# A recurrent and attention block on 8 cores: identity matmuls at the start, GpSimd subtracts for two units, three temporary weight places, a new order of units

## The edit

- 44 matmuls of the identity with itself are issued on TensorE before the token transposes, as soon as the constants are there.
- The first two units are cast in four pieces of 512 columns by ScalarE, and GpSimd, not VectorE, subtracts each piece; TensorE waits for pieces of those two units.
- Three raw places are added, each over a part of SBUF for as long as it is not otherwise used: one (R + 12) up to the first index step, two (R + 42, R + 50) from the last scan step to the first and the third pt_out step. Loads of the mask, and pt_out, wait for the places to be given back. The mask is loaded at the first index step rather than at the start.
- PLAN is reordered; the branch projections (br) have their own token "b" and come some units later. The last ga and gb units come before the last scores step.

```diff
--- before.py
+++ after.py
@@ -50,21 +50,22 @@
 
 OPEN_BANKS, PU_BANKS, TURN_BESIDE = (0, 1, 2, 6), (2, 6, 7), (4, 7)
 PU_RING = 8
+WARM = 44
 DIRECT = ("k", "v")
 K_BANKS = (0, 1, 2)
 SCORE_BANKS = (6, 7)
 PLAN = (
-    "ik0 o ik_out:0 rx0 o2 rx_out:0 rx1 rx_out:1 o split:0 o2 bd0 rx2 gates:0 gated:0 o lru_scan:0 o",
-    "rx_out:2 rx3 o lru_out:0 o rx_out:3 o split:1 o2 bd1 rx4 gated:1 gates:1 rx_out:4 lru_scan:1 o2 rx5",
-    "rx_out:5 o2 split:2 index:0 o index:1 o bd2 rx6 gates:2 gated:2 o lru_out:1 o index:2 lru_scan:2",
-    "rx_out:6 rx7 rx_out:7 index:3 index:4 o lru_out:2 split:3 o index:5 index:6 bd3 gates:3 gated:3",
-    "index:7 o lru_scan:3 o2 k0 k_out:0 o2 index_sum: o2 k_out:1 topk:0 k1 o topk:1 topk:2 o topk:3",
-    "topk:4 topk:5 o topk:6 scores:0 lru_out:3 topk:7 o2 k_out:2 o topk:8 k2 o2 k_out:3 topk:9 k3 topk:10",
-    "topk:11 o topk:12 o2 topk:13 scores:1 o topk:14 topk:15 o select: o k_out:4 bias:0 k4 o expo:0",
-    "norm:0 o k5 o bias:1 o4 expo:1 k_out:5 pt_out:0 norm:1 pt:0 o3 scores:2 pt_out:1 pt:1 o k_out:6 k6",
-    "bias:2 k7 expo:2 norm:2 k_out:7 o2 pt:2 scores:3 pt_out:2 o expo:3 bias:3 norm:3 o pt:3 pt_out:3 o2",
-    "xu0 o v1.0 xu1 o v0.0 v1.1 o v0.1 xu2 o xu3 v0.2 v0.3 yb_out:0 v1.2 yb_out:1 v1.3 ba0.0 ba0.1 ba1.0",
-    "ba2.0 ba3.0 ba1.1 ba2.1 ba3.1",
+    "ik0 o2 ik_out:0 o rx0 rx1 rx_out:0 rx_out:1 o split:0 o2 bd0 rx2 gated:0 gates:0 o2 lru_scan:0",
+    "rx_out:2 rx3 rx_out:3 o2 lru_out:0 split:1 o3 bd1 rx4 gated:1 gates:1 o2 lru_scan:1 rx_out:4 o rx5",
+    "rx_out:5 o split:2 index:0 o index:1 o index:2 o bd2 gated:2 gates:2 rx6 lru_out:1 o2 rx_out:6",
+    "index:3 lru_scan:2 rx7 rx_out:7 o lru_out:2 index:4 index:5 o split:3 index:6 index:7 o bd3 gated:3",
+    "gates:3 index_sum: o lru_scan:3 k0 topk:0 o k_out:0 o k_out:1 topk:1 topk:2 k1 topk:3 o topk:4 o2",
+    "topk:5 scores:0 o topk:6 topk:7 o2 k2 topk:8 lru_out:3 o k_out:2 topk:9 o2 k_out:3 topk:10 topk:11",
+    "k3 topk:12 o2 topk:13 topk:14 topk:15 o scores:1 o select: o bias:0 o2 k4 bias:1 o expo:0 o k_out:4",
+    "o norm:0 o expo:1 k5 o2 pt:0 k_out:5 o pt_out:0 o2 norm:1 scores:2 o pt_out:1 pt:1 k6 o k7 k_out:6",
+    "bias:2 expo:2 norm:2 o k_out:7 o pt:2 scores:3 b pt_out:2 expo:3 bias:3 norm:3 b pt:3 b pt_out:3 b",
+    "xu0 b b v1.0 xu1 v1.1 v0.0 xu2 b v0.1 v0.2 b xu3 v1.2 yb_out:0 v0.3 yb_out:1 v1.3 ba0.0 ba2.0 ba0.1",
+    "ba3.0 ba1.0 ba1.1 ba2.1 ba3.1",
 )
 
 
@@ -112,7 +113,8 @@
 
     own = blocks((("rg", 1), ("iq", 1))) + [("iq", 1, 0), ("iq", 1, 1), ("iq", 1, 2), ("iw", 0, 0), ("iq", 1, 3)]
     own += [("rg", 1, part) for part in range(4)]
-    own += blocks((("q", 2), ("ga", 4), ("gb", 4), ("br", 4)))
+    own += blocks((("q", 2), ("ga", 4), ("gb", 4)))
+    branch = blocks((("br", 4),))
 
     for token in " ".join(PLAN).split():
         name = token.rstrip("0123456789.:")
@@ -124,12 +126,14 @@
         if name == "o":
             for _ in range(*numbers or [1]):
                 unit(*own.pop(0))
+        elif name == "b":
+            unit(*branch.pop(0))
         elif name == "xu":
             unit("xu", 0, numbers[0])
             do(*(("pu_out", 4 * numbers[0] + j) for j in range(4)))
         else:
             unit(name, *numbers)
-    assert not own
+    assert not own and not branch
     for part in range(PARTS["wo"]):
         for i in range(4):
             unit("wo", i, part)
@@ -176,7 +180,13 @@
 
 LAST_K = units_before("scores", HEADS // 2 - 1)
 LAST_U = max([LAST_K] + [n for n, (kind, _i, _part) in enumerate(UNITS) if kind in ("ga", "gb")])
-RAW_PLACES = (places(range(68, 116, 8)) + places([36], LAST_K) + places([44], LAST_K, LAST_UNIT["ba", 3])
+AFTER_SCAN = units_before("lru_scan", 3)
+BEFORE_INDEX = units_before("index", 0) - 2
+BEFORE_PT = [units_before("pt_out", p) - 2 for p in (0, 2)]
+SCAN_PLACES = (7, 8)
+RAW_PLACES = (places(range(68, 116, 8)) + places([R + 12], 0, BEFORE_INDEX)
+              + places([R + 42], AFTER_SCAN, BEFORE_PT[0]) + places([R + 50], AFTER_SCAN, BEFORE_PT[1])
+              + places([36], LAST_K) + places([44], LAST_K, LAST_UNIT["ba", 3])
               + places([140], LAST_K) + places([0], LAST_U, LAST_UNIT["wo", 3])
               + places([9], LAST_U, LAST_UNIT["up", 3]) + places([18], LAST_U, LAST_UNIT["up", 8])
               + places([27], LAST_U, LAST_UNIT["up", 12]) + places([R + 14, R + 22], unit_at("xu", 0, 0))
@@ -355,8 +365,9 @@
     hi_ready, lo_ready, unit_done = sem("hi_ready"), sem("lo_ready"), sem("unit_done")
     drained = [sem(f"drained{b}") for b in range(8)]
     turn_done, misc_done = sem("turn_done"), sem("misc_done")
-    x_sq, x_root, x_rs, x_norm, feat_t, feat_hi, feat_lo, own_lo = (sem(n) for n in (
-        "x_sq", "x_root", "x_rs", "x_norm", "feat_t", "feat_hi", "feat_lo", "own_lo"))
+    x_sq, x_root, x_rs, x_norm, feat_t, feat_hi, feat_lo, own_lo, first_hi, first_lo = (sem(n) for n in (
+        "x_sq", "x_root", "x_rs", "x_norm", "feat_t", "feat_hi", "feat_lo", "own_lo",
+        "first_hi", "first_lo"))
     sp_step, sp_exp, zeroed = sem("sp_step"), sem("sp_exp"), sem("zeroed")
     ik_rounded, lru_conv, lru_hi, lru_lo, lru_a, lru_gated, lru_var, lru_mult, lru_u, lru_h, lru_y = (
         sem(n) for n in ("ik_rounded", "lru_conv", "lru_hi", "lru_lo", "lru_a", "lru_gated", "lru_var",
@@ -420,8 +431,10 @@
         for t in range(TT):
             sp.dma_start(xt[:, t], dram["x"][P * t:P * t + P, :]).then_inc(x_in[t], 16)
         for n, (kind, i, part) in enumerate(UNITS):
-            slot = RAW_PLACE[n][0]
+            slot, use, _before = RAW_PLACE[n]
             place_free(sp, n, RAW_PLACE)
+            if slot in SCAN_PLACES and use == 0:
+                sp.wait_ge(lru_y, KR // 2)
             if n < END:
                 sp.dma_start(raw[slot][:, 0:width(n)], dram["w_" + kind][i, part]).then_inc(raw_in[slot], 16)
             else:
@@ -445,6 +458,12 @@
     @block.gpsimd
     def _(pool):
 
+        for n in range(2):
+            slot = RAW_PLACE[n][0]
+            for j, c in enumerate(PIECES):
+                pool.wait_ge(first_hi, 4 * n + j + 1)
+                nc.gpsimd.tensor_tensor(w_lo[slot][:, c], raw[slot][:, c], w_hi[HI_PLACE[n][0]][:, c].bitcast(F32),
+                                        ALU.subtract).then_inc(first_lo, 1)
         pool.wait_ge(feat_t, KD)
         for v in (iq_hi, iq_lo):
             pool.memset(v[:].bitcast(F32), 0.0).then_inc(zeroed, 1)
@@ -474,6 +493,13 @@
             A.copy(w_hi[HI_PLACE[n][0]][:, 0:width(n)], raw[slot][:, 0:width(n)]).then_inc(hi_ready, 1)
 
 
+        def first(n):
+
+            slot = RAW_PLACE[n][0]
+            act.wait_ge(raw_in[slot], 16)
+            for c in PIECES:
+                A.copy(w_hi[HI_PLACE[n][0]][:, c], raw[slot][:, c]).then_inc(first_hi, 1)
+
         act.wait_ge(const_in, 16)
         act.wait_ge(sp_step, 2)
         A.activation(sp_t[:, 1], sp_t[:, 0], ACT.Exp, scale=-1.0).then_inc(sp_exp, 1)
@@ -485,14 +511,10 @@
             act.wait_ge(x_sq, t + 1)
             A.activation(ss1[:, t:t + 1], ss1[:, t:t + 1], ACT.Sqrt, bias=eps, scale=1.0 / D).then_inc(x_root, 1)
         for f in range(KD):
-            if f == 0:
-                hi(0)
-            if f == 10:
-                hi(1)
+            if f in (0, 8):
+                first(f // 8)
             act.wait_ge(feat_t, f + 1)
             A.activation(u_hi[:, f], bank[1 + f % 7][:], ACT.Copy, scale=par(PR_GMIX, f)).then_inc(feat_hi, 1)
-
-        act.dma_start(work[:], dram["mask"]).then_inc(mask_in, 16)
 
         def ik_out(_):
             b, _use = PLACE["ik", 0]
@@ -619,6 +641,9 @@
             key = ("index", c)
             b = PLACE[key][0]
             misc_ready(act, key)
+            if c == 0:
+                act.wait_ge(unit_done, BEFORE_INDEX + 1)
+                act.dma_start(work[:], dram["mask"]).then_inc(mask_in, 16)
             if c >= 2:
                 act.wait_ge(acc_done, c - 1)
             A.activation(relu_buf[:, c % 2], bank[b][:], ACT.Relu).then_inc(drained[b], 1)
@@ -649,6 +674,8 @@
         def pt_out(p):
             misc_ready(act, ("pt", p))
             act.wait_ge(lru_y, KR // 2)
+            if p in (0, 2):
+                act.wait_ge(unit_done, BEFORE_PT[p // 2] + 1)
             A.copy(pt_hi[:, p], bank[PLACE["pt", p][0]][:].rearrange("p (t n) -> p t n", t=TT)).then_inc(pt_rounded, 1)
 
         def pu_out(f):
@@ -706,7 +733,7 @@
                     V.tensor_tensor(w_lo[slot][:, c], raw[slot][:, c], w_hi[HI_PLACE[n][0]][:, c].bitcast(F32),
                                     ALU.subtract).then_inc(piece_lo, 1)
                 return
-            dve.wait_ge(hi_ready, SPLIT_RANK[n] + 1)
+            dve.wait_ge(hi_ready, SPLIT_RANK[n] - 1)
             if UNITS[n][0] == "xu":
                 for t in range(TT):
                     c = slice(WIDE * t, WIDE * t + WIDE)
@@ -753,10 +780,6 @@
             dve.wait_ge(x_rs, t + 1)
             V.tensor_scalar(xt[:, t], xt[:, t], rs1[:, t:t + 1], None, ALU.mult).then_inc(x_norm, 1)
```

(16 more changed lines are left out.)

## The computation

```python
u = rms_norm(h, norm_mix_g)
rx, rgate, q, k, v, iq, ik, iw, gate_a, gate_b = split(u @ w_in)
ya = rg_lru(conv(rx)) * gelu(rgate)            # a gated linear recurrence
# index scores from iq, ik, iw choose 128 keys per query; softmax attention over them
yb = dsa_sparse_attention(q, k, v, iq, ik, iw, slopes)
mixed = sigmoid(gate_a) * (ya @ w_branch_rnn) + sigmoid(gate_b) * (yb @ w_branch_attn)
h = h + mixed @ w_out
u = rms_norm(h, norm_mlp_g)
h = h + square(relu(u @ w_mlp_up)) @ w_mlp_down
return rms_norm(h, norm_final_g)
```

## Baseline

| what | us |
|---|---|
| median of 3 runs | 905.49 (903.72 to 909.44) |
| the profiled execution's own time | 915.25 |
| its span on the slowest core | 913.4 (all cores: 899.5 to 913.4) |
| TensorE matmuls busy | 770.0 (84%) |
| VectorE busy | 668.7 (73%) |
| ScalarE busy | 600.1 (66%) |
| GpSimd busy | 2.0 |
| DMA | 265.69 MB, mean 291 GB/s, weight queue 88.0% of the 16 engines' span |

### Its profile

The page is one execution under the profiler, slowest core; times in us unless marked ns, Lnnn a source line. Parts: engine busy times, 40 slices in busy tenths (PEclk is TensorE's granted clock), DMA queues, the critical chain, the costliest instruction groups (busy, mean ns, idle before and its releaser), DMA issues.

```text
span 913.4 us, 9275 instructions; the slowest of 8 cores (899.5 to 913.4 us)
## 1 busy us (share of the span) xinstructions
PE 770.0 (84%) x3580; PEld 603.1 (66%) x3580; DVE 668.7 (73%) x520; ACT 600.1 (66%) x555; POOL 2.0 (0%) x6
## 2 busy tenths in 40 slices
PE   2899999998999899999977978899768667666774
PEld 2788887877788688888955646777546444444443
DVE  4866769789888965533177978899777777777775
ACT  5747878977653744534265868999777656566664
POOL 0000000000000000000000000000000000000000
PEclk9999999999999999999997989999999999999998
DMA  9567586769898976999999999999999999999992
GB/s 277 203 196 230 163 269 205 232 190 298 283 319 255 339 266 204 311 335 339 327 336 311 332 345 329 345 316 334 339 343 326 337 340 339 323 337 339 341 324 60
DMA packets 37883, 265.69 MB, mean 291 GB/s; under 512 B 4240, under 2 KB 4496, under 8 KB 5904
## 3 DMA queue, kind: packets, MB, share of 16 engines
q1 hardware_dynamic: 37552, 264.58, 88.0%
q10 hardware_dynamic: 288, 0.52, 0.2%
HBM read 264.56 MB, written 0.52 MB: 290 GB/s over the span
## 4 chain that ended last, share of the span: by engine, by line
PE 38%; DMA 33%; DVE 12%; ACT 12%; issue 4%; SPq 0%; ACTq 0%; DVEq 0%
DMA raw<-w_dn 22%; DVE w_lo L718 10%; ACT w_hi L474 8%; PE bank L1137 7%; PE bank L1017 6%; PE bank L1018 6%; PE bank L1019 6%; PE bank L1138 6%; DMA raw<-w_up 3%; PE bank L1069 3%; DMA raw<-w_ga 2%; DMA raw<-w_gb 2%; DMA raw<-w_ik 2%; PE bank L1155 1%; DMA raw<-w_rx 1%
## 5 line engine op out<-in xcount | busy, mean ns | idle before, releaser
L718 DVE TENSOR_TENSOR w_lo<-raw,w_hi 128x2048 fp32r<-128x2048 f32 (+1 forms) x229 | 512.9, 2253 | 154.6 <-ACT w_hi L474 152.4
L474 ACT CAST w_hi<-raw 128x2048 fp32r<-128x2048 f32 (+1 forms) x229 | 427.9, 1877 | 172.1 <-DMA raw<-w_dn 67.9
L1137 PE MATMUL bank<-w_hi,hid 128*128 128x512 f32 x256 | 107.3, 419 | 59.8 <-DVE w_lo L718 59.6
L1137 PE MATMUL bank<-w_hi,u 128*128 128x512 f32 x256 | 109.9, 429 | 25.0 <-DVE w_lo L718 23.8
L1137 PEld LDWEIGHTS bank<-w_hi,hid 128*128 128x128 f32 x256 | 47.9, 187 | 96.3 <-DVE w_lo L718 87.8
L1138 PE MATMUL bank<-w_lo,u 128*128 128x512 f32 x256 | 102.5, 400 | 0.0
L1137 PE MATMUL bank<-w_hi,u_with_own 128*128 128x512 f32 (+1 forms) x240 | 95.4, 400 | 6.2 <-DVE w_lo L718 6.2
L1138 PE MATMUL bank<-w_lo,hid 128*128 128x512 f32 x256 | 100.6, 393 | 0.0
L1138 PE MATMUL bank<-w_lo,u_with_own 128*128 128x512 f32 (+1 forms) x240 | 92.9, 390 | 0.0
L1137 PEld LDWEIGHTS bank<-w_hi,u 128*128 128x128 f32 x256 | 49.4, 193 | 52.9 <-DVE w_lo L718 43.2
L1137 PEld LDWEIGHTS bank<-w_hi,u_with_own 128*128 128x128 f32 x240 | 46.2, 193 | 18.6 <-DVE w_lo L718 9.7
(11 more groups left out here) (179 smaller groups left out, 954.7 us busy)
## 6 DMA issues: line engine op xcount, KB each, us to landing
raw<-w_up SPq DMA_DIRECT2D x64, 1024.0 KB, 20.0
raw<-w_dn SPq DMA_DIRECT2D x63, 1024.0 KB, 33.9
raw<-w_ga SPq DMA_DIRECT2D x16, 1024.0 KB, 9.4
raw<-w_gb SPq DMA_DIRECT2D x16, 1024.0 KB, 10.7
raw<-w_wo SPq DMA_DIRECT2D x16, 1024.0 KB, 14.4
raw<-w_rg SPq DMA_DIRECT2D x8, 1024.0 KB, 11.2
raw<-w_rx SPq DMA_DIRECT2D x8, 1024.0 KB, 9.9
raw<-w_iq SPq DMA_DIRECT2D x8, 1024.0 KB, 7.5
```

The source lines that it names most:

```text
L474: A.copy(w_hi[HI_PLACE[n][0]][:, 0:width(n)], raw[slot][:, 0:width(n)]).then_inc(hi_ready, 1)
L718: V.tensor_tensor(w_lo[slot][:, 0:w], raw[slot][:, 0:w], w_hi[HI_PLACE[n][0]][:, 0:w].bitcast(F32), ALU.subtract).then_inc(lo_ready, 1)
L1137: T.matmul(dst[:, 0:cols], a[:, k], wh[:, kk], start=k == 0, stop=False)
```

## Timing with the edit

Run time went up by 0.54%.

The changed kernel takes 911.58 us (median of 10 runs), the kernel before 906.12 us: a ratio of 1.0054, 95% interval 1.0042 to 1.0066. It is slower by half a per cent.

A forecast was written before the change was run, and what follows sets the result against it. TensorE was taken to bound the kernel up to about 400 us, with transfers close behind, and full transfers late. Start 3 us, fewer waits 5 us and one MB ahead 3 us sum to 11 us: 895 us, range 883 to 908.

The forecast's parts named there:

- the branch projections move by a few units: Middle of the kernel: the branch projections move within the stretch bound by transfers, counted as nothing.
- The strongest way to the slower side: In-order loads and delayed subtracts: 10 us of new waiting without the middle's gain, about 915 us; slower 0.11.
- The part on the load queue: A load waiting for the last scan, or for a place to be given back, holds all loads behind it.
- The start, counted 3 us: First units: 1.5 us from GpSimd taking the subtract, half of 3.2 us from identity matmuls raising the clock.
- time saved before 400 us is handed to the end: Before 400 us: time saved or megabytes fetched ahead count at the end, at 3.1 us per MB.
- The places, counted 8 us: From 200 to 400 us: two more places give some 5 us of TensorE idle time and 3 us of transfer.
- The 5 us for waits: From 200 to 400 us: two more places remove some 5 of TensorE's 10.7 us of idle time.
- The 3 us for a megabyte ahead: When the scores end, one late place is still held, so one more MB is ahead: 3 us.
- late in the kernel the transfers are full: At 700 to 800 us the DMA engines are full at 333 GB/s; TensorE work saved late is worth nothing.

The follow-up runs named there:

- the first of before: The first profiled execution of the kernel before, with nothing changed; it took 915.25 us.

## Looking back

### Why the prediction was wrong

The prediction was 895 us, a gain of 11 us; measured were 911.58 us against 906.12 us, ratio 1.0054 (1.0042 to 1.0066).

**The main cause: the new order makes TensorE wait about 10 us for the sum of the index scores.** On the slowest core TensorE had written the sum into the one PSUM bank for turns (transposes of own-token results) at 204.3 us; VectorE read it only at 214.81 us, as the read stood behind a step that waits for ScalarE's gates, and the next turn sat 9.51 us for the bank (8.4 to 10.7 us on the eight cores). Behind the wait the array ran at 1.2 GHz, for 17 to 21 us in that region on every core against 3 to 7 us before; 32 matmuls that take 3.52 us took 6.83 us. With that one step moved behind the first k unit, the kernel took 906.01 us (ratio to before 1.0006, 0.9988 to 1.0023): 5.6 us less, and the loss against before is gone.

The prediction took the order for free: it said that the branch projections move by a few units, and priced nothing else of the reordering. That is the step that failed. It could be read in the diff: `index_sum` stands directly behind `gated` and `gates`, with a turn one unit later. The change with the order of before, all else kept, has a mean span of 896.3 us over all cores, with the new order 903.8 us: the order costs 7.5 us, of which moving the sum gives back 4.4 us. The rest, 3.1 us, stays open. With the sum moved the trace still shows two waits of 3 to 4 us, for banks that ScalarE has not yet read, and 13.7 to 17.1 us at the 1.2 GHz level; no run took these away, so their share is not shown.

The strongest way to the slower side was named as the load queue's order together with selection rounds that delay the subtracts, at about 915 us (its own 3 us for the start left out). Neither was the cause: the wait that made the kernel slower was for the sum, not for a subtract, and the queue's longest stop in the change (18.4 us on core 5) was for the place of the k unit that this wait held up. That 915 us lies near the 911.58 measured is luck. The part on the load queue does occur when all but the order is changed: there the queue stopped 8.6 us for the last scan, and the DMA share from 195 to 215 us was 0.63 instead of 0.96 (core 5).

**The start, counted 3 us, is worth nothing.** The identity matmuls and GpSimd's subtracts for the first two units, alone, gave a ratio of 1.0009 (0.9988 to 1.0030). TensorE was 1.0 us ahead at 204 us, level at 281 us and 0.1 us ahead at 332 us. The reason given for counting it, that time saved before 400 us is handed to the end, holds only for what is left when the last scores step ends: with six places the lead was spent waiting for loads, 1.3 us at 266 us on core 1. The half-speed matmuls at the start stayed, too: the clock of 1.00 from 10 to 20 us does not survive the gap before the first unit. The stretches of the change, slowest core (busy times, then granted clock, DMA share and GB/s):

```profile
10.00:14.00 4.00, 4.00 (x38) 4.00 (x37) 1.98 (x6) 3.97 (x5) 0.00 (x0) 1.00 0.99 320
14.00:20.00 6.00, 3.97 (x34) 3.46 (x33) 2.90 (x4) 3.44 (x7) 0.00 (x0) 1.00 1.00 325
20.00:26.00 6.00, 2.02 (x10) 1.49 (x9) 2.39 (x4) 5.42 (x10) 3.04 (x3) 0.55 0.98 341
26.00:32.00 6.00, 6.00 (x24) 5.02 (x25) 4.66 (x8) 6.00 (x12) 4.42 (x4) 0.60 1.02 350
```

TensorE is full to 14 us, two thirds busy to 20 us, one third busy to 26 us, and there the clock falls to 0.55, just before the first unit needs it.

**The places, counted 8 us (5 for waits, 3 for a megabyte ahead), are worth 3 to 4 us.** Everything but the new order gave 904.55 us, ratio 0.9968 (0.9944 to 0.9992), and the start's part in that is nil; by mean spans it is 896.3 against 900.1 us with the start alone, 3.8 us (the mask, loaded late to make room, included). The 5 us for waits were right in kind: the fourth and last scores step ended at 353.6 us instead of 357.5 us, although the load queue stopped 8.6 us for the last scan before the places could help. The 3 us for a megabyte ahead are the second step that failed, and here they are nothing. One late place is indeed given back only behind the last scores step, but its last load is for a unit that is multiplied ahead of that step (in the change `BEFORE_PT[1]` is 77, the last unit it may serve, counted from 0, and unit 78 is the first one behind the step). On every core of every traced kernel, with the places and without, the queue had issued 84 weight loads when that step ended, and on core 5 it stood still for 13.2 us before the next one in the kernel before as in the change with the old order.

In the new order the two late places are worth far more (without them the ratio to before is 1.0228, with them 1.0054): without them the last scores step ends at 373.7 us, with them at 358.2 us. This is why the change as a whole came out near zero: places that gain, and an order that spends it.

What held: late in the kernel the transfers are full (0.99 and 1.00 of the engines from 700 to 800 us, before and after), and a lead at 400 us is kept to the end. From the end of the last scores step to the end of the kernel 541 to 545 us passed on the median core in every trace but the first of before (548 us): what comes ahead of that step counts only by when it lets that step end.

### What to carry to other kernels

When a plan of steps for several engines is reordered, go through each moved step and ask on every engine what stands directly ahead of it in that engine's queue and which bank it holds meanwhile; a step that frees the only bank of a pool must not stand behind a wait for a third engine. Buffers borrowed for a time are to be priced at both ends: by the stop of the load queue until they are free, and by the loads that have been issued when they go back. Where the queue stops at the same load with them and without, as here at the 84th, they put no byte more ahead. Time saved ahead of a stretch that waits for loads is not handed on to the end.

### What the runs showed of the hardware

A wait of TensorE of 8.4 to 10.7 us cost more than itself: the k matmuls behind it ran at half speed (6.83 against 3.52 us for 32), and even waits of 3 to 4 us left 13.7 to 17.1 us at the 1.2 GHz level. The Trainium skill, "TensorE: Matmul & The Clock Gate", section "HAM oscillation — how this bites in real kernels", describes the same: idle gaps between groups of matmuls, there for transfers, let the clock drop and the next group starts slow. The trace agrees, by these numbers, for a gap with another cause.

VectorE did not take a ready step ahead of a waiting one: the sum was there at 204.3 us and was read at 214.81 us. The same page of the Trainium skill, section "Architectural detail: the array is 16× 32×32, not 1× 128×128", calls the queues of ScalarE and VectorE strict FIFO. The 10.5 us here agree with it.
